# One sum of squares for two RMS norms in a row, between two model stacks

### What is the reference?

```python
def rms(x):
    return x * lax.rsqrt(jnp.mean(x * x, axis=-1, keepdims=True) + EPS)   # EPS = 1e-6

# end of the first stack
x = rms(x) * final_norm_g
# begin of the second stack, layer 0
h = rms(x) * norm_g[0, 0] * (1.0 + sc_m) + sh_m
y = rglru_mixer(h, ...)
x = x + gt_m * rms(y) * norm_g[0, 1]
...
```

### What does the change do?

The product of both inverse roots is computed from the first squares alone. With m(v) the mean over features, the second norm needs m((g x rstd)^2) + EPS, and dividing by rstd^2 gives m(g^2 x^2) + EPS (m(x^2) + EPS) = m((g^2 + EPS) x^2) + EPS^2. Eight matmuls with the weights (g^2 + EPS)/D, broadcast along the columns of the stationary operand, give that sum; its inverse root is the product of both. `h` is scaled from the residual as it stood ahead of the final norm. Eight further matmuls, behind those, give the plain sum, and its inverse root is used to rewrite the residual after `h` has been written. The weights are computed once, in the first mixer stage. The second round of squares and its sum fall away.

```diff
+    "c": D, "final_g": 8, "zero": 1, "one": 1, "eps": 1, "eps_sq": 1,
...
+        rstd_final = sb("rstd_final", T)[:, :]
+        final = sb("final_weights", 16)
...
+                def twice_normed():
+                    pe.wait_ge(*at("final_weights"))
+                    for k in range(KT):
+                        pe.wait_ge(*at("sq", norm, k))
+                        ins = pe.matmul(banks[3][:, 0:T], final[:, k:k + 1].broadcast_to([P, P]), squares[:, k, :],
+                                        start=(k == 0), stop=(k == KT - 1))
+                    ins.then_inc(*PE.tick(("ms", norm + 1, KT - 1)))
+
                 def arm_ends():
                     pe.sem_inc(PE.sem, n0 + top - PE.n)
                     PE.n = n0 + top
                     PE.mark(("experts", l))
-                    mean_square(norm, range(KT), banks[2])
+                    if l == DEPTH - 1:
+                        twice_normed()
+                    mean_square(norm, range(KT), banks[5 if l == DEPTH - 1 else 2])
...
-            mean_square(5, range(KT), banks[7])
             rglru()
...
                 if l == 0:
                     lower_bounds()
+                    tt(final[:, 0:8], col("final_g", 0, 8), col("final_g", 0, 8), ALU.mult)
+                    ts(final[:, 0:8], final[:, 0:8], EPS, 1.0 / D, ALU.add, ALU.mult, ("final_weights",))
+                    tt(final[:, 8:16], col("final_g", 0, 8), col("norm_g_2", 0, 8), ALU.mult)
...
+            modulated_norm(5, mod(2), final[:, 8:16], 8, 27)
             vec.wait_ge(*at("rstd", 4))
             for k in range(KT):
-                stt(x[:, k, :], x[:, k, :], col("final_g", k), rstd, ALU.mult, ALU.mult, ("x", 5, k))
-            modulated_norm(5, mod(2), col("norm_g_2", 0, 8), 8, 27)
+                stt(x[:, k, :], x[:, k, :], col("final_g", k), rstd_final, ALU.mult, ALU.mult)
             rglru()
...
-            def inverse(n, bank):
+            def inverse(n, bank, eps="eps", into=rstd):
                 sc.wait_ge(*at("ms", n, KT - 1))
-                act(rstd, bank[:, 0:T], ACT.Ln, bias=col("eps"))
-                act(rstd, rstd, ACT.Exp, ("rstd", n), scale=-0.5)
+                act(into, bank[:, 0:T], ACT.Ln, bias=col(eps))
+                act(into, into, ACT.Exp, ("rstd", n), scale=-0.5)
...
-            inverse(4, banks[2])
-            for k in range(KT):
-                square_x(5, k, 1, ("x", 5, k))
-            inverse(5, banks[7])
+            inverse(5, banks[3], "eps_sq")
             shifted(5, mod(2), 0, 27)
+            inverse(4, banks[5], into=rstd_final)
             rglru()
```

More of the change, by code:

```diff
@@ L47 @@
 COLS = {
-    "c": D, "final_g": 8, "zero": 1, "one": 1, "eps": 1,
+    "c": D, "final_g": 8, "zero": 1, "one": 1, "eps": 1, "eps_sq": 1,
     "norm_mix_g": 8 * DEPTH, "norm_ffn_g": 8 * DEPTH, "b_ada": 48 * DEPTH, "b_ada_2": 48 * DEPTH,
@@ L2401 @@
         "final_g": columns(i["final_norm_g"]),
-        "zero": np.zeros((P, 1)), "one": one, "eps": np.full((P, 1), EPS),
+        "zero": np.zeros((P, 1)), "one": one, "eps": np.full((P, 1), EPS), "eps_sq": np.full((P, 1), EPS ** 2),
         "norm_mix_g": columns(i["norm_mix_g"]), "norm_ffn_g": columns(i["norm_ffn_g"]),
```

### Where does the old version spend its time?

How to read it: one execution, slowest core, us unless ns; L and a number is a source line. 1 busy time by engine, 2 the same in 40 slices (tenths; PEclk the granted TensorE clock), 3 DMA queues, 4 the chain that set the end, 5 groups by cost and what they waited for, 6 DMA issues and landing times. The chain is left out here.

```text
span 1762.5 us, 18877 instructions
## 1 busy us (share of the span) xinstructions
PE 1662.3 (94%) x7420; PEld 1137.0 (65%) x7420; DVE 758.6 (43%) x1454; ACT 429.0 (24%) x688; POOL 20.4 (1%) x23
## 2 busy tenths in 40 slices
PE   4999899999989997999999898899998999899997
PEld 3767743333367676333334687788886778788886
DVE  7766533233148664232230465577632451333301
ACT  4234211111042333111110453322202122322211
POOL 0100000000001000000000000000000000000000
PEclk9999899999999998999999999999998999999999
DMA  9547479999940763999999156477683223233240
GB/s 404 248 198 322 171 280 403 420 421 421 420 188 25 300 249 143 352 418 421 421 421 426 70 234 250 176 295 289 267 322 148 96 96 144 96 143 144 99 164 24
DMA packets 54527, 446.30 MB, mean 253 GB/s; under 512 B 6304, under 2 KB 6304, under 8 KB 6944
## 3 DMA queue, kind: packets, MB, share of 16 engines
q1 hardware_dynamic: 54432, 445.00, 62.8%
HBM read 443.93 MB, written 1.05 MB: 252 GB/s over the span
## 5 line engine op out<-in xcount | busy, mean ns | idle before, releaser
L442 PE MATMUL bank<-normed,weight_ring 128*128 128x256 f32 x1728 | 380.6, 384 | 16.9 <-ACT normed L1847 16.9
L442 PEld LDWEIGHTS bank<-normed,weight_ring 128*128 128x128 f32 x1728 | 332.3, 193 | 65.0 <-DVE normed L1208 18.7
L1245 DVE SCALAR_TENSOR_TENSOR weight_ring<-weight_ring,parameter_table 128x1024 f32<-128x1024 f32 x192 | 237.0, 1279 | 27.5 <-DMA weight_ring<-weights 27.4
L812 PE MATMUL bank<-weight_ring,arena 128*64 128x512 f32 x1024 | 244.3, 601 | 1.7 <-DVE arena L1216 1.7
L1216 DVE COPY arena<-bank 128x512 f32<-128x512 f32 (+3 forms) x136 | 78.9, 580 | 335.0 <-PE bank L735 102.2
L1847 ACT ACTIVATE arena<-bank,parameter_table 128x256 f32<-128x256 f32 (+1 forms) x182 | 101.5, 557 | 410.0 <-PE bank L442 203.0
L1208 DVE SCALAR_TENSOR_TENSOR arena<-bank,parameter_table,arena 128x255 f32<-128x255 f32 (+2 forms) x236 | 113.8, 482 | 184.7 <-ACT arena L1847 178.2
L1851 ACT ACTIVATE arena<-bank 128x512 f32<-128x512 f32 x120 | 71.6, 597 | 439.4 <-PE bank L735 135.9
L514 PE MATMUL bank<-normed,weight_ring 128*128 128x256 f32 (+1 forms) x672 | 154.2, 384 | 0.0
L1165 PE MATMUL bank<-arena,weight_ring 128*128 128x256 f32 x704 | 154.2, 379 | 0.0
L812 PEld LDWEIGHTS bank<-weight_ring,arena 128*64 128x64 f32 x1024 | 65.8, 136 | 128.5 <-issue 128.1
(11 more groups left out here) (157 smaller groups left out, 1389.3 us busy)
## 6 DMA issues: line engine op xcount, KB each, us to landing
weight_ring<-weights SPq DMA_DIRECT2D x310, 1024.0 KB, 10.7
weight_ring<-weights SPq DMA_DIRECT2D x43, 2048.0 KB, 9.3
weight_ring<-weights SPq DMA_DIRECT2D x16, 1408.0 KB, 6.3
parameter_table<-table SPq DMA_DIRECT2D x1, 3679.0 KB, 33.8
residual<-x_t SPq DMA_DIRECT2D x1, 1024.0 KB, 14.1
y_t<-residual SPq DMA_DIRECT2D x4, 256.0 KB, 2.1
parameter_table<-table SPq DMA_DIRECT2D x1, 727.5 KB, 4.2
weight_ring<-weights SPq DMA_DIRECT2D x2, 32.0 KB, 25.1
```

Source lines behind the costliest of these rows:

```text
L442: ins = pe.matmul(bank[0:width, (m - m0) * T:(m - m0 + 1) * T], w[:, k, m * P:m * P + width], rhs[:, k, :], start=start, stop=(k == nk - 1 ...
L812: ins = pe.matmul(bank[64 * j:64 * j + 64, :], mo.gath[:, half, k, rows:rows + 64], wv[:, 2 * kk + j, :], start=(k == 0), stop=(k == KT - 1))
L1245: vec.scalar_tensor_tensor(out=w, in0=w, scalar=col("one"), in1=row, op0=ALU.mult, op1=ALU.mult, accum_out=mods[:, 4 * j + m:4 * j + m + 1 ...
```

### What were the times without the change?

| | |
|---|---|
| time, median of 3 runs | 1764.79 us (1761.84 to 1767.64) |
| profiled execution: time, span | 1764.25 us, 1762.5 us |
| PE busy | 1662.3 us (94%) |
| PEld busy | 1137.0 us (65%) |
| DVE busy | 758.6 us (43%) |
| ACT busy | 429.0 us (24%) |
| HBM over the span | 252 GB/s |
| all matmuls of the helper that sums squares (L456) | 208 records, 66.2 us |

### What happened to the run time?

Change in run time: -0.49%.

| | before | after |
|---|---|---|
| median | 1765.29 us | 1755.01 us |
| range of the runs | 1761.84 to 1767.64 us | 1754.39 to 1756.66 us |
| span of the profiled execution | 1762.5 us | 1754.3 us |

The ratio after to before is 0.9951, 95% interval 0.9938 to 0.9964; it is not the quotient of the two medians, which is 0.9942. Of 1765.3 us that is 8.6 us less (6.4 to 10.9).

What follows compares the result with a forecast made beforehand. The prediction took one serial chain through ScalarE, TensorE and VectorE between the stacks as the bound: 8.2 us less 1.2 is 7.0, less 0.3 is 6.7; 1764.8 - 6.7 = 1758.1 us, range 1755.0 to 1761.5.

Steps and rivals of the forecast that it cites:

- the first step of the prediction: Between the stacks: scaling of h begins where the residual's rewriting began, so 8.2 us leave the serial chain.
- 1.2 us off: On TensorE ahead of rglru: the second eight matmuls take 3.5 us, so rglru starts 1.2 us after it could.
- a risk against the change: On rglru's first bank: a lowered granted clock, as between the layers, could take back up to 1.9 us.
- 0.3 us off: Allowance of 0.3 us for the clock on rglru's first bank and the three small operations of the first mixer.
- delay the first convolution step by about 3 us: On VectorE behind h: rewriting delays rglru's first convolution work about 3 us, made up in ScalarE's 5.75 us idle.
- the rival in which the moved work eats the gain: Rglru's convolutions: rewriting and inverse root (about 5 us) plus the clock's 1.9 leave no gain, 1765 us; within 0.3% 0.23.

### Why the prediction came out right, though one of its terms stood for something else

**The main cause.** The change shortens the one chain that TensorE waits for between the stacks. From the last residual update of the experts to the scaling of h it took 15.42 us before and 7.21 after. That was the first step of the prediction, 8.2 us by the distance between the rewriting of the residual and the scaling of h in the kernel before; the trace shows 8.21. That this chain sets the time, and not the amount of work, is shown by exchanging the two sums of the changed kernel, with no instruction more or less: h begins 3.46 us later, rglru 2.34 us later, and the kernel takes 0.9973 (0.9960 to 0.9987) of the time before instead of 0.9951 (0.9938 to 0.9964). The intervals overlap a little; the distances, from one trace of each, tell the two apart.

**What is given back.** The prediction took 1.2 us off because the eight matmuls of the plain sum stand ahead of rglru on TensorE. In the trace rglru begins 7.09 us earlier where h begins 8.21 us earlier, so 1.12 us are given back, as sized. But the prediction took this for the price of the sum, and that reading failed; that the size fits is luck. With the plain sum moved far back and five matmuls whose result nobody reads left in its place, rglru began only 0.39 us earlier than in the changed kernel. With nothing in its place it began 0.16 us earlier, and its second convolution step was reached 2.56 us later, because TensorE waited 3.25 us and the granted clock was 0.50 when rglru began. With eight unread matmuls there the clock was 1.00, and that step came 0.20 us earlier than in the changed kernel. So most of the 1.12 us stays when the sum is gone, and in these traces, one of each kernel, the sum pays for its place: it keeps TensorE busy while h is made. The whole time does not show it: the kernel with nothing in the place of the sum took 0.9951 of the time before, as the changed kernel did.

**The clock.** The prediction counted it as a risk against the change, up to 1.9 us (8.83 - 7.0 is 1.8), and took 0.3 us off for it together with the small operations. That loss did not come: after, the granted clock is 1.00 at the start of rglru. It was the kernel before that paid. There the granted clock was 0.65 over four microseconds of the second sum, and the second inverse root began 1.77 us behind the last square, where the first began 0.79 us behind:

```profile
988.86 0.47 ACT L1847 ACTIVATE rstd<-bank,parameter_table 128x256 f32<-128x256 f32 x1 [1.77 <-PE bank L456]
```

By these two waits, and as an estimate, 1.0 of the 8.2 us that left the chain was this late end of the second sum. The prediction's 8.2 us, a distance in the trace before, contained it without saying so; it does not come on top. The reverse is seen where the second round is left out but the rewriting stays ahead of h: h begins 3.63 us earlier, TensorE waits 6.87 us in one piece, the clock is 0.56 over the next 3.4 us, and 1.44 of the 3.63 us are lost. The Trainium skill, "TensorE: Matmul & The Clock Gate", section "HAM oscillation — how this bites in real kernels", tells of matmuls that start cold behind a wait of TensorE for a transfer. The traces agree for a wait for h, with 0.50 behind the wait of 3.25 us.

**What moved out of the way.** The rewriting of the residual behind h was expected to delay the first convolution step by about 3 us and to be made up before TensorE needs it. ScalarE's first step began 7.19 us behind rglru's first matmul before and 10.66 us after, with no idle time ahead of it; at the second it waits 2.27 us for TensorE. From rglru's first matmul to that second step it is 14.09 us both before and after. So nothing of it was paid there, and the rival in which the moved work eats the gain did not come.

**The size.** The forecast was 6.7 us, the boundary in the traces gives 7.09, and the measured ratio gives 8.6 (6.4 to 10.9), an interval that holds both. The two medians lie 10.3 us apart, and the time of 1755.01 us is at the lower edge of the forecast range, inside by 0.01 us; that much is luck. The additions outside the boundary (a table column, two tiles, three small VectorE operations) were run alone and gave a ratio of 1.0003 (0.9987 to 1.0019), so no gain is shown to come from them. What the profiled executions differ by beyond the boundary are stages whose code is the same. The experts of the second layer, from the scaling of h to the residual update, took 299.69 us before and 298.42 after, and 295.6 to 297.6 us in the traces of the six other kernels, none of which touches them. The last stage took 244.93 and 243.31 us; its entry, by windows of 22 us, first before:

```profile
1515.00:1537.00 22.00, 19.69 (x83) 16.70 (x82) 6.66 (x16) 10.02 (x17) 0.00 (x0) 0.90 0.06 12
```

then after:

```profile
1508.40:1530.40 22.00, 19.70 (x90) 16.97 (x89) 8.11 (x19) 10.03 (x17) 0.00 (x0) 0.98 0.12 34
```

The same matmuls were granted 0.90 in one and 0.98 in the other. At the start of the program it went the other way, from the timelines, first before, then after:

```profile
31.72 8.52 PE L442 MATMUL bank<-normed,weight_ring 128*128 128x256 f32 x32 [6.89 <-ACT normed L1847]
```

```profile
31.90 10.19 PE L444 MATMUL bank<-normed,weight_ring 128*128 128x256 f32 x32 [6.90 <-ACT normed L1863]
```

The same 32 records took 8.52 us in one execution and 10.19 in the other, behind waits that differ by 0.01 us. The Trainium skill, "TensorE: Matmul & The Clock Gate", section "What's actually happening", calls the number of slow matmuls at a kernel's start variable from run to run. These two rows agree, some 32 us into the program. That the 1.5 us between 7.09 and 8.6 come from such differences between executions fits the interval, but was not shown.

**Left open.** TensorE makes these sums at the end of an arm of the experts' branch and then jumps out of the arm to rglru. Where no long wait for h stands behind the jump, the first matmul of rglru started 1.94 us (five unread matmuls in the place of the sum) and 2.17 us (none) behind the start of h's scaling, where 1.22 us are enough in the kernels in which h came later. In both, some 3.8 to 4.0 us lie between the last square and that matmul. The same is seen at the end of the first layer's experts, which the change does not touch; before first, then after:

```profile
503.51 4.13 DVE L1208 SCALAR_TENSOR_TENSOR normed<-residual,gains,rstd 128x256 f32<-128x256 f32 x8 [2.76 <-ACT rstd L1847]
```

```profile
505.76 4.13 DVE L1221 SCALAR_TENSOR_TENSOR normed<-residual,gains,rstd 128x256 f32<-128x256 f32 x8 [2.77 <-ACT rstd L1863]
```

The matmuls that take this h begin at 505.49 and 508.19 us, 1.98 and 2.43 us behind the scaling; in the traces of all eight kernels it is 1.88 to 2.43 us, and 3.7 to 4.3 us behind the last square. At both places, in every trace, one packet of the DMA queue that the profile calls "instruction" (q8) moves 0.9 to 1.7 us behind the last square. So what the prediction charged to the sum may be the price of the jump, a load of code perhaps; no kernel without the jump was run.

### What carries over to other kernels?

Two norms in a row can be had from one set of squares, and what it is worth is read from the chain to the first consumer, not from the work saved: put the sum that the consumer waits for first, and everything else behind it. Ahead of a change that moves work out of a wait of the matrix engine, look at the granted clock on both sides of that wait: a sum that fills it can be worth more than the place it takes (here the second convolution step of the next stage came 23.64 us behind the last residual update with the sum in the wait, and 26.20 us behind it with nothing there, in one trace of each). A gain of some microseconds in a program of 1760 is best read as a distance between two events beside the change, since stages with the same code differed by up to 4 us from one execution to the next.

### What did the runs show of the hardware that was not expected?

Eight matmuls whose result nobody reads, put into TensorE's wait for h, made the matmuls behind them faster: 27.79 us instead of 30.59 for 128 records, at a granted clock of 1.00 instead of 0.50 at their start. A wait of 2.31 us at the same place left the clock at 1.00, waits of 3.25 and 6.87 us were followed by 0.50 and 0.56. The length of the wait alone does not decide, though. At a later norm in the kernel before, the clock was 0.63 from 1112.8 to 1117.4 us, behind a wait of 2.31 us, and 12 records took 4.52 us, where they take 2.6 at 0.22 each:

```profile
1112.87 4.52 PE L442 MATMUL bank<-normed,weight_ring 128*128 128x256 f32 x12 [2.31 <-ACT normed L1847]
```

A stationary operand that is one column broadcast to 128 took as long as a full matrix: 16 records in 3.62 us for either.
